# The three lightest experts of a mixture in plain fp32, in two column tiles of 64 slots

### What is the reference?

```python
N_EXPERTS, TOP_K_EXPERTS, D_MODEL, FF_EXPERT = 8, 2, 1024, 3584

def swiglu(u, w_gate, w_up, w_down):
    return (jax.nn.silu(u @ w_gate) * (u @ w_up)) @ w_down

def moe_swiglu(u, w_router, b_router, w_gate, w_up, w_down):
    tok = u.reshape(bn * s, d)
    logits = tok.astype(f32) @ w_router.astype(f32) + b_router.astype(f32)
    top_val, top_idx = lax.top_k(logits, TOP_K_EXPERTS)
    gates = jax.nn.softmax(top_val, axis=-1)
    combine = jnp.einsum('tk,tke->te', gates, jax.nn.one_hot(top_idx, N_EXPERTS, dtype=f32))
    out = jnp.zeros((bn * s, d), f32)
    for e in range(N_EXPERTS):
        out = out + combine[:, e:e + 1] * swiglu(tok, w_gate[e], w_up[e], w_down[e]).astype(f32)
```

### Which lines change?

The eight turns become places: five big ones (letter b) as before, and three small ones (letter s), the second, fifth and eighth. VectorE ranks the experts by the number of their tokens; expert 0 stays in the first place, and the three lightest of the other seven go to the small places. A small turn has 64 slots. TensorE multiplies the weights as they lie in the ring, in plain fp32: the slots are the stationary operand, 64 columns wide, and two column tiles take the two halves of the weight columns, so that the result is 128 partitions by 256 columns for gate and up, and by 512 for down. No w_hi and w_lo are made in a small turn, and a half of a ring slot is free when TensorE has used it. SyncE reads the number of the next expert from a table in SBUF. The loops run over three places at a time. If a small expert has over 64 tokens, 64 is added to its count and it gets an extra turn.

```diff
+KINDS = "bsbbsbbs"
+assert len(KINDS) == E and KINDS[0] == "b" and KINDS[0:5] == KINDS[3:8]
+LOOP = 2
+CAP = P // 2
+RANKS = [0] * E
+for n, place in enumerate([i for i in range(1, E) if KINDS[i] == "b"]):
+    RANKS[place] = 1 + n
+for n, place in enumerate([i for i in range(1, E) if KINDS[i] == "s"]):
+    RANKS[place] = E - 1 - n
+SMALL = KINDS.count("s")
...
+            def lead(i, at_, e):
+
+                for m in range(NS1):
+                    for j in range(2):
+                        moe_wait(m, j, at_, KINDS[i - 1])
+                        moe_load(m, j, e)
+
+            def rest(i, at_, e, ms=range(NS1, NI)):
+
+                for m in ms:
+                    for j in range(2):
+                        moe_wait(m, j, at_, KINDS[i])
+                        moe_load(m, j, e)
 
...
-            with sp.Fori(0, E - 1) as e:
-                for m in range(NS1, NI):
-                    for j in range(2):
-                        moe_wait(m, j, e)
-                        moe_load(m, j, e)
-                for m in range(NS1):
-                    for j in range(2):
-                        moe_wait(NI + m, j, e)
-                        moe_load(m, j, e + 1)
-            for m in range(NS1, NI):
-                for j in range(2):
-                    moe_wait(m, j, E - 1)
-                    moe_load(m, j, E - 1)
-                if m == NS1 + 2:
-                    sp.wait_ge(y_stored, 16 * E)
-                    rows_back(0)
-                if m == NS1 + 9:
-                    sp.wait_ge(scatter_added, NT)
-                    rows_back(1)
+            rest(0, turn_at(0), 0)
+            sp.wait_ge(order_ready, 1)
+            with sp.Fori(0, LOOP) as n:
+                for i in (1, 2, 3):
+                    e = sp.value_load(order_tab[0:1, bass.ds(n * 3 + i, 1)], min_val=0, max_val=E - 1)
+                    lead(i, turn_at(i, n), e)
+                    rest(i, turn_at(i, n), e)
+            e = sp.value_load(order_tab[0:1, E - 1:E], min_val=0, max_val=E - 1)
+            lead(E - 1, turn_at(E - 1), e)
+            rest(E - 1, turn_at(E - 1), e, range(NS1, NS1 + 3))
...
+                    rows, y = (y_rows, y_sb) if KINDS[e - 1] == "b" else (y_halves, y_sb[:, 0:512])
+                    pool.indirect_dma_start(rows[:, :], bass.IndirectOffsetOnAxis(ap=y_index[:, 0:1], axis=0), y,
...
+            def small_expert(at_, gather_next):
+
+                def half_here(kind, b, j):
+                    m = moe_at[kind, b]
+                    pe.wait_ge(half_fill[moe_slot(m)][j], at_.each(16 * PER, 16 * (m // NS1 + 1)))
+                    return slot_ap(moe_slot(m))
+
+                def project(kind, b, bank):
+                    for j in range(2):
+                        w_ = half_here(kind, b, j).rearrange("p (k n) -> p k n", k=KD)
+                        for k in range(4 * j, 4 * j + 4):
+                            if kind == "gate" and b == 0 and k % 4 == 0:
+                                pe.wait_ge(e_hi_ready, at_.each(2, j + 1))
+                            for i in range(2):
+                                w = mm(ps[bank][CAP * i:CAP * i + CAP, 0:256], e_s[:, k, :], w_[:, k, i * 256:(i + 1) * 256],
+                                       start=k == 0, stop=k == KD - 1, tile_position=(0, CAP * i))
+                        w.then_inc(small_used, 1)
+
+                def transposes(b):
+                    pe.wait_ge(mid_ready, at_.each(MB, UF + b + 1))
+                    for j in range(2):
+                        w = tr(ps[2][:, j * P:(j + 1) * P], mid_e[:, j * P:(j + 1) * P])
+                    w.then_inc(midT_done, 1)
+
+                def down(b, js=(0, 1)):
+                    pe.wait_ge(midT_ready, at_.each(MB, UF + b + 1))
+                    for j in js:
+                        w_ = half_here("down", b, j).rearrange("p (k n) -> p k n", k=4)
+                        for c in (2 * j, 2 * j + 1):
+                            for i in range(2):
+                                w = mm(ps[4][CAP * i:CAP * i + CAP, :], eT_s[:, b % 2, c % 2, c // 2, :],
+                                       w_[:, c, i * 512:(i + 1) * 512], start=b == 0 and c == 0,
+                                       stop=b == MB - 1 and c == NCI - 1, tile_position=(0, CAP * i))
+                        w.then_inc(small_used, 1)
+
+                for b in range(MB):
+                    pe.wait_ge(silu_done, at_.each(MB, UF + b))
+                    project("gate", b, 0)
+                    if b == 0:
+                        pe.wait_ge(mid_ready, at_.each(MB, UF))
+                    if b:
+                        transposes(b - 1)
+                    project("up", b, 1)
+                    if b == 1:
+                        pe.wait_ge(y_sb_ready, at_.each(2, 2))
+                    if b and b < MB - 1:
+                        down(b - 1)
+                    if gather_next:
+                        next_tokens(at_, b)
+                down(MB - 2, (0,))
+                transposes(MB - 1)
+                down(MB - 2, (1,))
+                down(MB - 1)
+
...
+            def scatter_small(at_):
+
+                pe.wait_ge(selT_ready, at_.each(1, 1))
+                pe.wait_ge(y_sb_ready, at_.each(2, 4))
+                for t in range(NT):
+                    for i in range(2):
+                        r = slice(CAP * i, CAP * i + CAP)
+                        mm(ps[(6, 4)[t] + i][:, :], selT[r, t * P:(t + 1) * P].bitcast(F32), y_sb[r, 0:512],
+                           start=True, stop=True).then_inc(scatter_done, 1)
+
...
-            with pe.Fori(0, E - 1) as e:
-                expert(e, e, True)
+            forms = {"b": expert, "s": small_expert}
+            expert(turn_at(0), True)
+            with pe.Fori(0, LOOP) as n:
+                for i in (1, 2, 3):
+                    forms[KINDS[i]](turn_at(i, n), True)
...
+                    if kind == "b":
+                        w = fn(e_hi[:, ks, :], x_e[:, ks, :], ACT.Copy)
+                    else:
+                        w = fn(e_s[:, ks, :], x_e[:, ks, 0:CAP], ACT.Copy)
+                    w.then_inc(e_hi_ready, 1)
+
+            def small_expert(at_, after):
+
+                def silu_of(b):
+                    act.wait_ge(small_used, at_.small(HE, 2 * (moe_at["gate", b] + 1)))
+                    act.wait_ge(midT_done, at_.each(MB, UF + b))
+                    fn(mid_e[:, 0:256], ps[0][:, 0:256], ACT.Silu).then_inc(silu_done, 1)
+
+                def midT_of(b):
+                    act.wait_ge(midT_done, at_.each(MB, UF + b + 1))
+                    fn(eT_s[:, b % 2], ps[2][:, 0:256].rearrange("p (j i t) -> p j i t", j=2, i=2), ACT.Copy).then_inc(midT_ready, 1)
+
+                for b in range(MB):
+                    if b:
+                        midT_of(b - 1)
+                    silu_of(b)
+                    if b == 5 and after:
+                        slots_in(at_)
+                midT_of(MB - 1)
+                if after:
+                    act.wait_ge(small_used, at_.small(HE, 2 * (moe_at["up", MB - 1] + 1)))
+                    slots_high(at_, after)
+
...
+            def places():
+
+                chained(V.scalar_tensor_tensor(load_key, cnt, float(E), iota(E), ALU.mult, ALU.add))
+                chained(V.memset(load_key[:, 0:1], 1e6))
+                chained(V.tensor_tensor(greater, load_key.unsqueeze(1).broadcast_to([P, E, E]),
+                                        load_key.unsqueeze(2).broadcast_to([P, E, E]), ALU.is_gt))
+                chained(V.tensor_reduce(rank, greater, AX.X, ALU.add))
+                chained(V.tensor_tensor(here, rank.unsqueeze(1).broadcast_to([P, E, E]),
+                                        cst[:, C_RANK:C_RANK + E].unsqueeze(2).broadcast_to([P, E, E]), ALU.is_equal))
+                chained(V.tensor_tensor(products, by_expert.unsqueeze(2).broadcast_to([P, 7, E, E]),
+                                        here.unsqueeze(1).broadcast_to([P, 7, E, E]), ALU.mult))
+                chained(V.tensor_reduce(by_place, products, AX.X, ALU.add))
+                V.tensor_copy(order_tab[:, :], by_place[:, 6, :]).then_inc(order_ready, 1)
 
...
+                chained(V.tensor_scalar(small_of, rank, E - SMALL - 0.5, float(CAP), ALU.is_gt, ALU.mult))
+                step(V.tensor_tensor(cnt, cnt, small_of, ALU.add))
+                step(V.tensor_tensor(possel, possel, small_of.unsqueeze(1).broadcast_to([P, NT, E]), ALU.add))
+                step.wait()
...
+                for i in range(2):
+                    r = slice(CAP * i, CAP * i + CAP)
+                    step(V.tensor_copy(gate_half[r, :], gate_row[r, 1, i * 512:(i + 1) * 512]))
+
+
...
+            def select(tab, i, kind):
 
                 step.wait()
+                step(V.tensor_copy(info_of, tokens_of(tab, bass.ds(i, 1))))
+                step.wait()
+                if kind is None:
+                    for t in range(NT):
```

(190 more changed lines are left out.)

168 lines of the change are left out of this document (95 added, 73 removed).

### What does the profiler show before the change?

One profiled execution on the slowest core, in us unless ns is written; L12 is line 12 of the kernel. 1 busy time (PEld: TensorE's weight loads), 2 busy tenths in 40 slices (PEclk: granted clock), 3 DMA queues, 4 the chain that ended last, 5 costly groups with the idle time before them and its releaser, 6 DMA issues.

```text
span 1517.0 us, 21347 instructions
## 1 busy us (share of the span) xinstructions
PE 1474.7 (97%) x7105; PEld 1154.2 (76%) x7106; DVE 1301.0 (86%) x1829; ACT 1027.3 (68%) x1329; POOL 108.5 (7%) x107
## 2 busy tenths in 40 slices
PE   4999999999999999999999999999999999999998
PEld 2645478888895588888888888888888888888886
DVE  6897657885688479899999989989989989989997
ACT  3304354443456468888888888888888888888786
POOL 5251000000000000000001001001001001001000
PEclk9999999999999999999999999999999999999999
DMA  9734978874566099999999999999999999999980
GB/s 308 293 112 151 386 292 290 322 251 165 197 222 245 33 347 392 396 353 390 396 360 384 397 351 384 397 362 375 394 373 370 392 370 370 396 369 367 396 340 30
DMA packets 209809, 482.36 MB, mean 318 GB/s; under 512 B 8084, under 2 KB 14534, under 8 KB 209622
## 3 DMA queue, kind: packets, MB, share of 16 engines
q1 hardware_dynamic: 205888, 468.91, 83.6%
q0 software_dynamic: 3216, 11.57, 2.0%
q10 hardware_dynamic: 646, 1.16, 0.3%
HBM read 473.74 MB, written 7.86 MB: 317 GB/s over the span
## 4 chain that ended last, share of the span: by engine, by line
PE 91%; DVE 4%; DMA 3%; ACT 1%; issue 1%; SPq 0%; DVEq 0%; ACTq 0%
PE ps L879 25%; PE ps L881 25%; PE ps L880 25%; PE ps L885 3%; PE ps L1059 3%; PE ps L1423 2%; PE ps L1184 1%; DMA ring<-in_w_ada 1%; DMA ring<-in_e_w_out 1%; PE ps L1090 1%; PE ps L904 1%; PE ps L1041 1%; PE ps L1077 1%; DVE work L2364 1%; PE ps L1154 0%
## 5 line engine op out<-in xcount | busy, mean ns | idle before, releaser
L1743 ACT ACTIVATE w_hi<-ring 128x1024 fp32r<-128x1024 f32 (+2 forms) x572 | 595.6, 1049 | 212.8 <-PE ps L881 204.4
L2118 DVE TENSOR_TENSOR w_lo<-ring,w_hi 128x1024 fp32r<-128x1024 f32 (+2 forms) x572 | 669.7, 1200 | 69.8 <-ACT w_hi L1743 55.8
L879 PE MATMUL ps<-w_hi,e_hi 128*128 128x512 f32 x896 | 355.5, 397 | 0.4 <-DVE w_lo L2118 0.3
L881 PE MATMUL ps<-w_hi,e_lo 128*128 128x512 f32 x896 | 349.6, 390 | 0.0
L880 PE MATMUL ps<-w_lo,e_hi 128*128 128x512 f32 x896 | 348.8, 389 | 0.0
L2118 DVE TENSOR_TENSOR w_lo<-ring_more,w_hi 128x1024 fp32r<-128x1024 f32 x192 | 231.7, 1223 | 15.5 <-ACT w_hi L1743 6.3
L1743 ACT ACTIVATE w_hi<-ring_more 128x1024 fp32r<-128x1024 f32 x192 | 202.7, 1060 | 47.4 <-PE ps L881 47.4
L881 PEld LDWEIGHTS ps<-w_hi,e_lo 128*128 128x128 f32 x896 | 168.1, 188 | 36.2
L879 PEld LDWEIGHTS ps<-w_hi,e_hi 128*128 128x128 f32 x896 | 168.3, 188 | 35.0 <-DVE w_lo L2118 1.6
L880 PEld LDWEIGHTS ps<-w_lo,e_hi 128*128 128x128 f32 x896 | 168.5, 188 | 32.9
L879 PE MATMUL ps<-w_hi,eT_hi 128*128 128x512 f32 x448 | 176.0, 393 | 0.0
(11 more groups left out here) (322 smaller groups left out, 1574.3 us busy)
## 6 DMA issues: line engine op xcount, KB each, us to landing
ring<-in_moe_w_gate SPq DMA_DIRECT2D x96, 1024.0 KB, 7.7
ring<-in_moe_w_up SPq DMA_DIRECT2D x80, 1024.0 KB, 7.9
ring<-in_moe_w_down SPq DMA_DIRECT2D x64, 1024.0 KB, 7.8
ring<-in_w_ada SPq DMA_DIRECT2D x24, 2048.0 KB, 12.1
ring_more<-in_moe_w_down SPq DMA_DIRECT2D x48, 1024.0 KB, 7.7
ring_more<-in_moe_w_up SPq DMA_DIRECT2D x32, 1024.0 KB, 8.2
ring_more<-in_moe_w_gate SPq DMA_DIRECT2D x16, 1024.0 KB, 7.7
ring<-in_ff_w_gate SPq DMA_DIRECT2D x5, 2048.0 KB, 9.1
```

Of the source, the lines that this page charges most:

```text
L879: mm(o, xh, wh, start=start, stop=False)
L881: return mm(o, xl, wh, start=False, stop=stop)
L1743: fn(w, src, ACT.Copy).then_inc(hi_ready, 1)
L2118: V.tensor_tensor(w_lo[0:n, c, 0:f], src, w_hi[0:n, c, 0:f].bitcast(F32), ALU.subtract).then_inc(lo_ready, 1)
```

### How fast was the old version?

| | before |
|---|---|
| time, median of 3 (lowest to highest) | 1519.53 us (1519.35 to 1525.84) |
| profiled execution, span | 1517.0 us |
| PE busy | 1474.7 us (97%) |
| PEld busy | 1154.2 us (76%) |
| DVE busy | 1301.0 us (86%) |
| ACT busy | 1027.3 us (68%) |
| DMA | 482.36 MB, mean 318 GB/s |
| chain that ended last | PE 91%, DVE 4%, DMA 3% |
| mean granted TensorE clock | 0.994 |

### Did it help?

New time over old: 0.9662, so faster.

| | before | after |
|---|---|---|
| time, median (lowest to highest) | 1521.03 us of 4 runs (1519.35 to 1525.84) | 1468.37 us of 4 runs (1465.67 to 1471.39) |
| profiled execution, span | 1517.0 us | 1466.6 us |
| DMA | 482.36 MB, mean 318 GB/s | 482.49 MB, mean 329 GB/s |

The ratio is 0.9662, with a 95% interval of 0.9634 to 0.9689: the kernel is faster by 53 us. The forecast was 1475 us, in a range of 1461 to 1491.

The account below looks back on a forecast made before the run. TensorE bounds the kernel before, the weight transfers after: loads ending at about 1458 us plus a 15 us tail give a span of 1473, and 2.5 us to measured time gives 1475 us, range 1461 to 1491.

Parts of the forecast that it names:

- TensorE set the pace before, with the transfers close behind.: Expert stage before the change: TensorE always busy, 119 us per expert; weight transfers next at an estimated 115 us.
- What a small expert costs TensorE: 78 us, against 119.: TensorE in a small turn: 21 weight items of 3.5 us, 74 us, about 78 with transposes.
- Most of it can't be had, since the transfers take over: TensorE's own sum falls by 123 us, but after the first small expert eats the ring, transfers set the pace.
- The end of the loads at 1458 us.: Weight loads from 536 us: 352 MB at 393 GB/s, 896 us, 921 with indirect transfers, ending at about 1458.
- 15 us from the last load to the end.: Behind the last small expert: half an item, scatter products and final norm, 15 us in all.
- The extra turn for a light expert with over 64 tokens.: If the third lightest ranked expert has over 64 tokens: an extra turn, some 125 us, kernel about 1600 us.

### Why was the prediction right?

**TensorE set the pace before, with the transfers close behind.** Right. The kernel before had TensorE busy 749.95 of 750 us in the expert stage with the transfers at 380 GB/s; after the change they run at 393 over the same 750 us and never reach more than about 398 in any 20 us. The forecast put the pace of the loads at 115 us per expert, against 119 for TensorE. After the change the second small turn starts at 1007.0 us and the third at 1349.0: 342 us for three experts, 114 each.

**What a small expert costs TensorE: 78 us, against 119.** Right. It was computed from fp32 products of another part of the kernel, where four column tiles take 16 records in 1.92 us. With only half the bytes to load in the small turns, the first two of them took 78 us each, the first with no gap. The computed 123 us off TensorE's own work are thus about right too: that kernel took 121 us less than the one before.

**Most of it can't be had, since the transfers take over: the main cause of the outcome.** Shown, from both sides. With half the bytes in the small turns and TensorE's instructions unchanged, the time fell from 1468.4 to 1397.6 us: as the kernel stands, the loads hold back 71 us. And with the fifth place big again, which puts some 40 us of work back on TensorE, the time was 1465.2 us, no slower than 1468.4: TensorE's work in that turn is not what the time hangs on. (That kernel also has its loops written out, which was not measured alone; its loads end within 2 us of the same time.) The gain of 53 us is what lay between TensorE's pace and that of the loads, and it has two parts. The loads end at 1448 us in place of 1474, as their slots are no longer held by TensorE. And the way from the last load to the end is 18 us in place of 43, as the ring no longer stands full at the end. The small turn in place 8 alone brings only the second part, 22.5 us: its loads ended at 1476 us and its last instruction at 1491.8.

**The end of the loads at 1458 us.** Ten us too late, and this term had two errors in it. The sum took 352 MB at 393 GB/s from 536 us, 896 us, and added 3.5 us for each of seven pairs of indirect transfers, because the rate fell once per expert near them, to some 320 GB/s. In the trace after, all transfers together from 536 to 1449 us are 357 MB at 391 GB/s in the mean, 17 us more than the 896 and not 25. The first error is a count: about 346 of the 352 MB of weights move after 536 us, some 6 MB lie in the ring by then, and indirect transfers and rows add 11 MB, so that what stands beside the weights costs about its own bytes. The second is a cause. The falls are not the price of the indirect transfers, as windows of 5 us show (busy us for PE, PEld, DVE, ACT and POOL, then PEclk, DMA share, GB/s). Before the change:

```profile
615.00:620.00 5.00, 5.00 (x24) 4.09 (x24) 4.21 (x6) 3.44 (x4) 1.81 (x1) 1.00 1.04 386
645.00:650.00 5.00, 5.00 (x23) 3.91 (x22) 5.00 (x5) 4.48 (x5) 0.00 (x0) 1.00 0.97 343
665.00:670.00 5.00, 5.00 (x23) 4.01 (x22) 4.96 (x7) 4.96 (x7) 0.00 (x0) 1.00 0.99 309
```

After it:

```profile
890.00:895.00 5.00, 5.00 (x24) 4.14 (x23) 4.72 (x5) 4.18 (x6) 4.79 (x1) 1.00 1.04 404
```

Before, the gather is issued at 617 us with no fall, and the rate falls from 645 us on, 35 us ahead of the first store at 679.6. After, a store is issued at 890.2 us, and the rate is 404 GB/s; at another, at 1236.3 us, it is 405. The falls stand at the change of experts where the big turn holds the ring: 358 and 337 GB/s at 640 to 680 us after the change too, ahead of the first small turn, and with the small turn in the last place alone 337 GB/s at 1380 to 1400 us; behind the first small turn, with slots free, no 20 us are below 382. VectorE, whose w_lo frees the slots, is busy nearly all of the 5 us in the falls. That slots come late there fits all of this, but no run moved VectorE's work at the change of experts to test it.

**15 us from the last load to the end.** It was 18. From the start of the last half of down at 1452.5 us to the end it is 14 us, as counted; the rest is that TensorE can start this half only 4 us after the rate has fallen off at 1448, when its load has landed. The errors of the two terms cancel in part, 10 us against 3 (and from span to measured time it was 1.8 us where 2.5 were counted), which is why the forecast was 7 us too high.

**The extra turn for a light expert with over 64 tokens.** The forecast gave a run of some 1600 us if such an expert came up. It didn't: TensorE has 1056 + 288 = 1344 records of gate and up in small turns, which is 3 turns of 14 items of 32, and the final norm follows the eighth turn with no extra turn between. So this cost was not measured.

### What carries over to other kernels?

Before taking work off the engine that sets the pace, compute the pace of the next limit from a stretch in which nothing held it, and expect the gain to end there: here 41 us less work per small turn on TensorE became 53 us in all instead of 123, and the middle one of the three turns was worth nothing: without it the time was 1465 us, against 1468. A full prefetch ring at the end of a kernel is time that can be won: a last stage that is faster than its loads works it off, here for some 25 us. The most direct sign of which side holds is what the loading engine waits for: for free slots in 596 of 750 us before, in 226 after. Read a fall in the transfer rate together with who holds the slots, before you charge it to the traffic that happens to stand beside it.

### What did the runs show of the hardware?

Two column tiles of 64 columns overlap even when their products are not in turns in the queue: with four products (8 records) of one tile ahead of four of the other, an item took 4.0 us, and in turns 3.5; one after the other it would need 7 by an estimate from the four column tiles (16 records of 512 columns in 1.92 us, four at a time). In the trace of that kernel, with four products of a tile in a row, records of down products (L1630) start among those of up products (L1614) that stand ahead of them in the program, at 694.30 us for one. The Trainium skill, in "TensorE: Matmul & The Clock Gate", Part 3 on packing small matmuls, says that matmuls start and end strictly in the order of the program; the starts that this trace gives disagree with that for different column tiles in fp32. Whether the ends do too can't be said, since the ends in these traces are modelled.

The loads, in rows of 2 KB for gate and up and of 4 KB for down, held 393 to 394 GB/s over 750 us with 16 engines busy all the time (share 1.04). The Trainium skill's "DMA: Bandwidth & Descriptors", Bandwidth, gives 425 GB/s for a single 16 MB transfer with the other core of the pair idle; the highest stretch of 5 us between 530 and 1445 us was 417 here before the change and 416 after it.
